# A semaphore signal moved ahead of five row loads on the GpSimd queue of a two-layer hybrid trunk kernel

## The diff under test

On POOL's queue the drain that raises `u_free` moves from behind the five row loads to ahead of them, right behind the wait on `chunk_rdy`. No instruction is added or removed, in either layer.

```diff
@@ -568,12 +568,12 @@
                     e.dma_start(RA[:, cc, :], mod_dram[cc:cc + 1, l, 2 * D:3 * D].to_broadcast((P, D))
                                 ).then_inc(S["ld_g1"], 16)
                 e.wait_ge(S["chunk_rdy"], 2 * NT * (l + 1))
+                e.drain().then_inc(S["u_free"], 1)
                 for cc in range(2):
                     for j, dst in ((3, RB), (4, RC)):
                         e.dma_start(dst[:, cc, :], mod_dram[cc:cc + 1, l, j * D:(j + 1) * D].to_broadcast((P, D))
                                     ).then_inc(S["ld_rows"], 16)
                 e.dma_start(nrow2, n2row[l:l + 1].to_broadcast((P, D))).then_inc(S["ld_rows"], 16)
-                e.drain().then_inc(S["u_free"], 1)
 
                 for t in range(NT):
                     e.wait_ge(S["h2_rdy"], NT * l + t + 1)
```

## What the kernel has to compute

```python
sh1, sc1, g1, sh2, sc2, g2 = modulation(cond, lp['mod_w'], lp['mod_b'])   # six rows of 1024
mix, k, v, st = mixer(rms_norm(x, lp['norm1']) * (1 + sc1) + sh1, lp, ...) # conv, SSD, attention, w_out
x = x + g1 * mix
x = x + g2 * hierarchical_moe(rms_norm(x, lp['norm2']) * (1 + sc2) + sh2, lp)
```

## The kernel as it stood

| | us |
|---|---|
| median of 3 runs | 1383.5 |
| lowest and highest run | 1380.93 and 1384.88 |
| the profiled execution | 1380.93 |
| its span in the profile | 1379.2 |
| PE busy | 1173.4 (85%) |
| DVE busy | 706.6 (51%) |
| ACT busy | 280.2 (20%) |
| POOL busy | 106.9 (8%) |

### Profiler output for the unedited kernel

The page is one execution under the profiler, slowest core; times in us unless marked ns, Lnnn a source line. Parts: engine busy times, 40 slices in busy tenths (PEclk is TensorE's granted clock), DMA queues, the critical chain, the costliest instruction groups (busy, mean ns, idle before and its releaser), DMA issues.

```text
span 1379.2 us, 20219 instructions
## 1 busy us (share of the span) xinstructions
PE 1173.4 (85%) x7522; PEld 661.8 (48%) x7522; DVE 706.6 (51%) x1625; ACT 280.2 (20%) x700; POOL 106.9 (8%) x163
## 2 busy tenths in 40 slices
PE   5999999889986787987859999988899589689681
PEld 3555544554552444554424555555445355356440
DVE  3355877785376231332362687877754732233224
ACT  1210043662111000000022013347312110000000
POOL 2000000001001110110000000000100021111100
PEclk9999999999988998999989999999999589899996
DMA  9311101248459999999960211015573489999996
GB/s 375 161 69 58 62 31 39 93 168 319 171 192 388 415 420 420 418 418 420 410 260 14 85 59 61 1 62 191 203 318 134 177 351 418 419 419 420 419 400 245
DMA packets 59762, 334.58 MB, mean 243 GB/s; under 512 B 10672, under 2 KB 10672, under 8 KB 27404
## 3 DMA queue, kind: packets, MB, share of 16 engines
q1 hardware_dynamic: 45216, 295.78, 52.9%
q0 software_dynamic: 14448, 37.50, 7.1%
HBM read 320.31 MB, written 25.51 MB: 251 GB/s over the span
## 4 chain that ended last, share of the span: by engine, by line
PE 48%; DMA 17%; SPq 14%; DVE 9%; issue 5%; ACT 3%; DVEq 2%; PEld 2%; POOL 0%; ACTq 0%; PEldq 0%; POOLq 0%
PE bank L1762 13%; SPq L389 11%; PE bank L2061 10%; PE bank L1693 9%; DMA ring<-in_stream 8%; DMA U<-in_stream 5%; PE bank L2178 3%; PE bank L2211 3%; SPq L387 2%; DVE U L1276 2%; DMA CAT<-moe_in,tabs 1%; PE bank L2077 1%; DMA U<-moe_out 1%; PE bank L1850 1%; PE bank L1876 1%
## 5 line engine op out<-in xcount | busy, mean ns | idle before, releaser
L1762 PE MATMUL bank<-HT,ring 128*128 128x512 f32 (+1 forms) x640 | 175.4, 435 | 2.1 <-issue 2.1
L2178 PE MATMUL bank<-U,HT 128*32 128x256 f32 (+2 forms) x992 | 150.8, 410 | 24.8 <-DMA ring<-in_stream 12.1
L2178 PE MATMUL bank<-ring,HT 128*32 128x256 f32 (+2 forms) x800 | 139.8, 415 | 34.8 <-DMA U<-in_stream 25.2
L1693 PE MATMUL bank<-ring,HT 128*128 128x512 f32 x320 | 148.3, 605 | 2.9 <-ACT HT L658 1.4
L1762 PEld LDWEIGHTS bank<-HT,ring 128*128 128x128 f32 x640 | 97.3, 191 | 79.8 <-issue 79.8
L2178 PEld LDWEIGHTS bank<-U,HT 128*32 128x32 f32 (+2 forms) x992 | 87.1, 135 | 62.8 <-issue 42.7
L1119 DVE SCALAR_TENSOR_TENSOR U<-U,prm 128x655 f32<-128x655 f32 x120 | 107.9, 899 | 7.7 <-issue 0.4
L2061 PE MATMUL bank<-ring,HT 128*128 128x512 f32 x240 | 106.3, 592 | 0.0
L2178 PEld LDWEIGHTS bank<-ring,HT 128*32 128x32 f32 (+2 forms) x800 | 76.8, 136 | 61.0 <-issue 44.6
L1555 DVE TENSOR_TENSOR HT<-bank,HT 128x256 f32<-128x256 f32 x32 | 13.6, 424 | 177.0 <-ACT HT L888 177.0
L888 ACT ACTIVATE HT<-bank 128x256 f32<-128x256 f32 x32 | 12.3, 383 | 412.5 <-PE bank L2178 412.5
(11 more groups left out here) (372 smaller groups left out, 1693.1 us busy)
## 6 DMA issues: line engine op xcount, KB each, us to landing
ring<-in_stream SPq DMA_DIRECT2D x142, 1024.0 KB
U<-in_stream SPq DMA_DIRECT2D x72, 1024.0 KB, 26.2
spare<-in_stream SPq DMA_DIRECT2D x24, 1024.0 KB, 25.4
RAB<-in_stream SPq DMA_DIRECT2D x14, 1024.0 KB
U<-moe_out SPq DMA_DIRECT2D x20, 512.0 KB, 8.1
U<-in_stream SPq DMA_DIRECT2D x14, 512.0 KB
CAT<-in_stream SPq DMA_DIRECT2D x14, 512.0 KB
RAB<-mod_rows POOLq DMA_DIRECT2D x12, 512.0 KB, 7.7
```

The lines of the kernel that those rows point to most:

```text
L1693: ins = e.matmul(bank[:], HT[:, k, t * P:(t + 1) * P], wide(q, k), start=(k == 0), stop=(k == KD - 1))
L1762: ins = e.matmul(out, wt(q)[:, k, P * (n % 2):P * (n % 2) + P], HT[:, k, lo:lo + w], start=(k == 0), stop=(k == KD - 1))
L2178: ins = e.matmul(PS[2 + p][s, FF * j:FF * j + FF], xgT[:, p, k, s], w, start=(k == 0), stop=(k == KD - 1))
```

## Forecast, written ahead of the run

PE and DVE up to the router and the weight stream behind it were taken to set the time. Delay 6.6 plus clock 2.7 us, times 2 layers, gave 18.6 on 1380.93: 1399.5, put at 1401; range 1383 to 1410.

## On the chip

Run time went up by 1.7%.

The change makes the kernel slower: 1406.37 us (median of 4 runs, 1405.39 to 1408.11) against 1382.26 for the kernel before, a ratio of 1.0173 with a 95% interval of 1.0153 to 1.0194, some 24 us. The predicted 1401 was in the right direction and 5 us short. The span of the profile after is 1404.7 us.

The account below looks back on a forecast made before the run.

Parts of the forecast that it names:

- The gain of the earlier signal: SP's wait at `u_free`: raised 6.4 us sooner in each layer, worth nothing because SP next waits for PE.
- The drain waits for what is ahead of it: POOL's queue: drain ends about 0.6 us after the last landing ahead of it, so `u_free` rises at 330.7, not 337.1.
- Rival 2: POOL's drain is short behind only gate loads, returning near 325; SP's tiles delay gate loads too: 1395 to 1410; 0.08 beyond 1405.
- The deadline of 345.5: DVE ahead of `cat_out(4)`: row loads may land until 350.55 - 5.05 = 345.5 at no cost; later microseconds count fully.
- The landing: Last of five row loads lands at 352.1 (349.9 to 354.3), delaying each layer by 6.6 us (4.4 to 8.8).
- the reckoning by bytes: Row loads beside SP's burst: 2.62 MB at 119 GB/s from 331.9 take 22.0 us, landing at 353.9.
- The clock: Behind PE's new gap ahead of `projected(6)`: granted clock near 0.5, adding 2.7 us (0 to 2.8) in each layer.
- Rival 1: Row loads share bytes equally with SP's burst, about 203 GB/s each, landing at 344.8: no change, 1381 to 1385; chance 0.25.
- the deciding rate of 193 GB/s: Row loads beside SP's burst: above 2.62 MB in 13.6 us the cost is nothing, below it real.
- Rivals 3 and 4: 3: delay but clock holds, 13.2 us, 1394, within main case's 0.58; 4: earlier burst gains at most 6.4 us per layer, 0.04.

Follow-up runs that it names:

- two-tile run: Changed kernel with only two of SP's seven tiles loaded early, the other five waiting for the row loads (`ld_rows`): 1380.89 us, ratio 0.9996 to the kernel before.
- the fence: Changed kernel with SP waiting for the five row loads (`ld_rows`) before its burst of seven tiles: 1381.29 us, ratio 0.9996 to the kernel before.
- the run with PE kept busy: Changed kernel with 30 bf16 matmuls into a free bank while PE waits for `h2_turned(0)`: 1399.20 us, ratio 1.0131 to the kernel before.
- The run with 4 KB rows: Changed kernel with each of SP's seven burst tiles loaded as two halves with 4 KB rows instead of 8 KB: 1388.33 us, ratio 1.0049 to the kernel before.

## Review

### Why the prediction came true, and where its sizes were off

- **The gain of the earlier signal is nothing.** Right. SP was woken 8.1 us earlier, 1.7 more than forecast, as the two gate loads landed in 3.7 and 4.6 us instead of 4.0 and 6.4; all of it went into the wait for PE at L2065. The two-tile run with its ratio of 0.9996 shows the early tiles to be worth nothing even when they cost nothing, and the fence shows the whole burst 4.7 us later than before to cost nothing.
- **The drain waits for what is ahead of it.** Supported: it ended at 329.0, 0.4 us after the second gate load's landing at 328.6, as it had ended 0.6 us after the last row's, and without it SP was woken at once. Rival 2, a short drain, didn't come about; the run without a drain showed its price, 1401.6 us, within the 1395 to 1410 given.
- **The deadline of 345.5.** Right: from L1355 to `cat_out(4)` it took 358.86 - 353.81 = 5.05 us, the very number of the sum, and landings of 341.8 and 345.0 cost nothing while 347.6 cost a gap of 2.71 us. (In the changed kernel's profile PE ran 0.9 us later already ahead of the gap, so the deadline there was 346.4, and 353.7 - 346.4 = 7.3 is the growth of the gap.)
- **The landing.** Forecast 352.1, measured 353.7. This is the term that was mis-sized. The pitch was right: the first row landed 9.1 us after its issue at 329.58, so at 338.7, and the last at 353.7, 3.8 us apart. What was off is the first landing. I had taken the middle between 4.0 without a stream and 8.8 under one; it was 9.1, that is the value of the loads under a stream, although the burst was only starting. I had discounted for a gather in the queue; the discount was wrong. Why the first landing takes so long, no run separates. That the rows were issued 1.1 us earlier than assumed hid part of it. The delay at PE came to 7.4 and 8.7 us against 6.6, together 2.9 us more. (The 1.2 us for the start, in the reckoning by bytes, can be read in the trace of before: the first gate load was issued at 323.20, and the first packets of POOL's queue ran at 324.45.)
- **The clock.** Forecast 2.7 us for each layer, an estimate from the gap of 7.18 us ahead of 428.44 and the 5.6 us at a clock of 0.52 behind it, half of which are lost; measured 2.8 in layer 0 and 3.9 in layer 1, and the run with PE kept busy gave back 7 to 8 us in all. The half clock behind the gap came as expected (0.50), the second layer 1.2 us dearer: the second spell of half clock was no part of the prediction. Both terms of the sum were too small, by 2.9 and 1.3 us over the two layers, so the total didn't come near by errors that cancel, but for the 1.1 us of the earlier issue.
- **Rival 1, equal shares.** It lost: 30% of the bytes, and the deciding rate of 193 GB/s was not reached (2.62 MB in 21 us are 125 GB/s). The run with 4 KB rows brings it nearly about, and then the cost is nearly gone, as it said.
- **Rivals 3 and 4.** The clock didn't hold, and nothing was gained anywhere.

### What to carry to other kernels

A signal that lets a large prefetch start is worth moving only if something waits for the prefetch; if its next wait is for another engine anyway, the earlier start can only bring it beside smaller transfers that somebody does wait for. Before such a move, look up for each transfer in flight in the new place by when it must have landed, and price it at its share of the bytes, which here changed with the size of the packets beside it: the rows got 30% of the bytes beside 8 KB rows, and 45% beside 4 KB. Where the move is wanted all the same, let the prefetch wait for the small loads, or let the reader of the small loads do its other work first; and look for the cost of a gap at TensorE in two places, the idle time and the slow clock behind it, which here added some 40% to it.

### What the runs showed of the hardware

- Five broadcast loads of 512 KB, in rows of 4 KB, beside a stream of 8 KB rows: 9.1 us to the first landing and 3.8 us apart, against 4 us and 1.3 apart with free engines; 30% of the bytes. Beside a stream of 4 KB rows: 7.3 us to the first landing, 45% of the bytes. I had not expected the first landing to be as late at the start of a burst as in the middle of a stream.
- A drain on GpSimd behind its DMAs ended 0.4 to 0.6 us after the last of them had landed: 11.0 us behind seven loads, 5.1 behind two. A plain semaphore increment in its place didn't wait for them.
- Idle for 7.8 us, TensorE was granted half the clock from within the gap until 5.6 us after it (8.8 us in layer 1: until 4.5 us after it); idle for 2.0 us behind 6.6 us of filling work, it stayed at full clock. Gaps of 2.71 and 3.18 us left the instructions right behind at full clock (the eight transposes took 1.06 us), one of 3.39 us did not (1.94 us); but behind all gaps of 2.56 to 3.18 us a spell of half clock came 12 to 13 us later and cost about 1.7 us each time.
